# Attention stage of a decoder layer: scores of two head pairs at once, mask and minimum in one VectorE step, ring places freed in steps

**Trace summary.** One profiled execution on the slowest core, in us unless ns is written; L12 is line 12 of the kernel. 1 busy time (PEld: TensorE's weight loads), 2 busy tenths in 40 slices (PEclk: granted clock), 3 DMA queues, 4 the chain that ended last, 5 costly groups with the idle time before them and its releaser, 6 DMA issues.

```text
span 209.4 us, 2653 instructions; the slowest of 8 cores (205.5 to 209.4 us)
## 1 busy us (share of the span) xinstructions
PE 193.0 (92%) x1043; PEld 109.2 (52%) x1043; DVE 69.0 (33%) x136; ACT 74.3 (36%) x145; POOL 17.1 (8%) x29
## 2 busy tenths in 40 slices
PE   5889999999999999999999998979999999997570
PEld 1579978899999556633334345423333333332120
DVE  0399494916567321623322323053000000000013
ACT  3298399466453138504235184040111211000000
POOL 1013500000370040400000000000000000000000
PEclk9999999999999999999999999999999999999997
DMA  5999999999999999579999999999999999999911
GB/s 149 245 332 297 348 342 335 273 336 343 343 335 357 330 344 334 203 224 297 316 322 358 311 372 330 343 360 338 347 352 340 358 343 354 335 310 302 344 73 50
DMA packets 12446, 64.52 MB, mean 308 GB/s; under 512 B 1545, under 2 KB 1929, under 8 KB 6290
## 3 DMA queue, kind: packets, MB, share of 16 engines
q1 hardware_dynamic: 12128, 64.20, 91.5%
q10 hardware_dynamic: 306, 0.15, 0.3%
HBM read 64.09 MB, written 0.26 MB: 307 GB/s over the span
## 4 chain that ended last, share of the span: by engine, by line
PE 62%; DMA 23%; SPq 5%; ACT 4%; DVE 3%; issue 2%; DVEq 0%; ACTq 0%
PE bank L948 26%; DMA raw_loads<-in_w 23%; PE bank L904 20%; SPq L414 4%; PE bank L1092 3%; PE bank L899 3%; PE bank L1102 2%; PE bank L1116 1%; PE bank L1158 1%; ACT kv_then_probabilities L571 1%; PE bank L1086 1%; ACT L571 1%; DVE weight_parts L686 1%; PE bank L1137 1%; PE bank L1194 1%
## 5 line engine op out<-in xcount | busy, mean ns | idle before, releaser
L904 PE MATMUL bank<-weight_parts,x_t 128*128 128x288 f32 (+1 forms) x168 | 31.9, 346 | 0.3 <-DVE weight_parts L686 0.3
L686 DVE TENSOR_TENSOR weight_parts<-raw_loads,weight_parts 128x1024 fp32r<-128x1024 f32 (+2 forms) x25 | 27.3, 1106 | 14.4 <-ACT weight_parts L487 14.1
L904 PEld LDWEIGHTS bank<-weight_parts,x_t 128*128 128x128 f32 x168 | 28.3, 198 | 3.3 <-DVE weight_parts L686 0.5
L487 ACT ACTIVATE weight_parts<-raw_loads 128x1024 fp32r<-128x1024 f32 (+2 forms) x25 | 23.2, 941 | 10.9 <-PE bank L904 4.7
L817 DVE BATCH_NORM_STATS2 bn_statistics<-bank 128x6 f32<-128x512 f32 x2 | 1.4, 699 | 65.7 <-PE bank L948 65.7
L904 PE MATMUL bank<-x_t,weight_parts 128*128 128x384 f32 x96 | 18.1, 336 | 0.0
L904 PEld LDWEIGHTS bank<-x_t,weight_parts 128*128 128x128 f32 x96 | 17.0, 188 | 0.7
L948 PE MATMUL bank<-raw_loads,hidden_t 128*64 128x512 f32 x56 | 13.1, 599 | 3.5 <-DMA raw_loads<-in_w 3.5
L948 PE MATMUL bank<-raw_loads,x_own 128*64 128x512 f32 x64 | 16.1, 608 | 0.0
L948 PE MATMUL bank<-raw_loads,h_t 128*64 128x512 f32 x72 | 16.0, 593 | 0.0
L605 ACT ACTIVATE deviation<-deviation,eps 128x1 f32<-128x1 f32 x2 | 0.6, 294 | 39.1 <-DVE deviation L824 39.1
(11 more groups left out here) (176 smaller groups left out, 242.6 us busy)
## 6 DMA issues: line engine op xcount, KB each, us to landing
raw_loads<-in_w SPq DMA_DIRECT2D x28, 1024.0 KB, 24.1
late_raw_loads_of_ring<-in_w SPq DMA_DIRECT2D x12, 1024.0 KB, 25.6
raw_loads<-in_w SPq DMA_DIRECT2D x12, 512.0 KB, 17.0
late_raw_loads_of_x<-in_w SPq DMA_DIRECT2D x4, 1024.0 KB, 21.9
raw_loads<-in_xw SPq DMA_DIRECT2D x8, 336.0 KB, 9.4
raw_loads<-in_xw SPq DMA_DIRECT2D x8, 256.0 KB, 9.3
late_raw_loads_of_values<-in_w SPq DMA_DIRECT2D x2, 1024.0 KB, 27.3
late_raw_loads_of_keys<-in_w SPq DMA_DIRECT2D x2, 1024.0 KB, 28.8
```

What stands on the lines that cost most here:

```text
L487: ins = nc.scalar.activation(high, src, copy)
L686: nc.vector.tensor_tensor(dst, src, high.bitcast(F32), ALU.subtract).then_inc(signal, 1)
L904: ins = nc.tensor.matmul(out_, stationary(s), moving(m), start=first and n == 0, stop=last and n == 2)
```

**Old kernel.**

| | before |
|---|---|
| time, median of 3 runs | 210.72 us (210.68 to 211.44) |
| the profiled execution: span of its slowest core (core 0) | 209.4 us |
| spans of the eight cores | 205.5 to 209.4 us |
| PE busy | 193.0 us (92%) |
| VectorE busy, ScalarE busy | 69.0 us (33%), 74.3 us (36%) |
| HBM read | 64.09 MB, 307 GB/s over the span |
| chain that ended last | PE 62%, DMA 23%, sync queue 5%, ScalarE 4%, VectorE 3% |

**Task.**

```python
proj = x @ w_in                                   # q_a, kv_a, k_r, qkv_d, gates
y_a = mla_attention(q_a, kv_a, k_r, ...) @ w_o_mla   # 8 heads, 64 + 32 rotary, causal, 512 keys
o_b = dilated_attention(q, k, v)                  # 8 heads of 64, ALiBi, three dilated windows, merged
y_b = o_b @ w_o_dil
g = sigmoid(gates + b_gate)
mixed = (g[:, :, 0] * y_a + g[:, :, 1] * y_b) @ w_out
h = layer_norm(ALPHA * x + mixed, ln1_g, ln1_b)
f = square(relu(h @ w_ff1)) @ w_ff2               # hidden width 4096
return layer_norm(ALPHA * h + f, ln2_g, ln2_b)
```

**Patch.**

- The order `MIDDLE` is new: the latents come first, all gate units (z) stand behind the last latent; the rotary and MLA query transposes (`q_t`) move to around dqk 7; a dummy Exp loads ScalarE's table before dqk 7.
- `scores(n)` computes two head pairs in two banks. Odd pairs swap their heads' rows (`slot_of`), so that the four products lie in the four quarters of the PE array.
- Queries are stored negated and scaled. The causal mask is no longer added by a matmul but, like the dilated bias, by VectorE: one `tensor_tensor_reduce` adds it, writes SBUF and takes the minimum, which is the negated maximum. It replaces the scaled add (dilated only), the `reduce_max` and the scaling of the maximum.
- Of the six ring places, three are free after dqk 7, one after ukv 0 and two after ukv 1.
- `pv_out` copies two steps at once; banks of the latents and of dq_t change.

```diff
-    z.0 z.1 z.2 dq_t.0 latent.0 latent.1 scores.0 latent.2 max.0 scores.1 latent.3 ukv.0
-    exp.0 q_t.0 latent.4 max.1 scale.0 latent.5 exp.1 q_t.1 latent.6 scale.1
-    latent.7 ukv.1
-    z.3 p_t.0 z.4 p_copy.0 scores.2 z.5 z.6 max.2 pv.0 p_t.1 z.7 z_end.0 pv_out.0 p_copy.1 exp.2 scores.3 z.8 scale.2
...
+    latent.0 latent.1 dq_t.0 latent.2 scores.0 max.0 exp.0 max.1 latent.3 ukv.0 scale.0 exp.1 scale.1
+    latent.4 p_t.0 p_copy.0 scores.1 max.2 p_t.1 p_copy.1 max.3 exp.2 latent.5 scale.2 exp.3 scale.3
+    pv.0 pv.1 pv_out.0 latent.6 p_t.2 p_t.3 p_copy.2 p_copy.3 latent.7 ukv.1
+    z.0 z.1 scores.2 max.4 exp.4 max.5 pv.2 pv.3 pv_out.1 scale.4 exp.5 z.2 scale.5 z.3 z.4
+    p_t.4 p_copy.4 p_t.5 p_copy.5 scores.3 max.6 exp.6 max.7 scale.6 exp.7 z.5 scale.7 pv.4 pv.5 pv_out.2
+    to_sigmoid.0 z.6 z.7 z_end.0 p_t.6 p_copy.6 p_t.7 p_copy.7 z.8 z.9 z_t.0 pv.6 pv.7 pv_out.3
+    z.10 sigmoid.0 z.11 z.12 z.13 z.14 z.15 z_end.1 o.0 o.1 z_t.1 sigmoid.1 o.2 o.3 z_end.2
+    o.4 o.5 z_t.2 mix_b.0 o.6 o.7 z_end.3 z_t.3
...
-UKV_BANK = [2, 3, 4, 2, 3, 4, 2, 3]
+UKV_BANK = [6, 7, 5, 6, 7, 5, 6, 7]
...
+def slot_of(pair, head):
+
+    return head ^ pair % 2
...
-ORDER += _units("uq", 0, NQL) + [("uq_end", 0)] + _units("dqk", 6, KD) + [("dqk_end", 0)]
+ORDER += _units("uq", 0, NQL) + [("uq_end", 0)] + _units("dqk", 6, 7) + [("q_t", 0), ("to_exp", 0)] + _units("dqk", 7, KD)
+ORDER += [("dqk_end", 0), ("q_t", 1)]
...
+RING_FREE = {("dqk", KD - 1): AFTER_RING[0:3], ("ukv", 0): AFTER_RING[3:4], ("ukv", 1): AFTER_RING[4:6]}
+PLACE_FREE = {NRAW + s: u for u, places in RING_FREE.items() for s in places}
...
-    _late = {("dqk_end", 0): AFTER_X, ("latent", 2 * PAIRS - 1): AFTER_RING, ("pv", PAIRS - 1): AFTER_VALUES,
+    _late = {("dqk_end", 0): [*AFTER_X, *RING_FREE[("dqk", KD - 1)]], ("latent", PAIRS - 1): RING_FREE[("ukv", 0)],
+             ("latent", 2 * PAIRS - 1): RING_FREE[("ukv", 1)], ("pv", PAIRS - 1): AFTER_VALUES,
...
-                elif SLOT[n] - NRAW in AFTER_RING:
-                    sp.wait_ge(unit_done, UN[("ukv", 1)] + 1)
+                elif SLOT[n] in PLACE_FREE:
+                    sp.wait_ge(unit_done, UN[PLACE_FREE[SLOT[n]]] + 1)
...
             def maximum(g):
+
                 n, w = g % 2, DKEYS if g < PAIRS else S
-                dve.wait_ge(sc_ps, g + 1)
+                dve.wait_ge(sc_ps, g // 2 + 1)
...
-                    nc.vector.scalar_tensor_tensor(out=src, in0=bank[n][:, 0:w], scalar=DIL_SCALE, in1=bias[:, n, :],
-                                                   op0=ALU.mult, op1=ALU.add).then_inc(sc_read, 1)
...
-                link(nc.vector.reduce_max(mx[:, n:n + 1], src, AX.X))
...
-                nc.vector.tensor_scalar(nm[:, n:n + 1], mx[:, n:n + 1], -1.0 if g < PAIRS else -MLA_SCALE, None, ALU.mult).then_inc(max_set, 1)
+                    added = bias[:, n, :]
+                else:
+                    dve.wait_ge(mask_set, 1)
+                    added = mask[:, :]
+                nc.vector.tensor_tensor_reduce(out=prob[:, n, 0:w], in0=bank[n][:, 0:w], in1=added, scale=1.0, scalar=LARGEST,
+                                               op0=ALU.add, op1=ALU.min, accum_out=nm[:, n:n + 1]).then_inc(max_set, 1)
...
             def z(n, u):
                 b, k = divmod(n, KD)
                 if n == 0:
-                    pe.wait_ge(uq_read, 2)
                     pe.wait_ge(xo_set, KD)
+                if k == 0:
+
+                    pe.wait_ge(ukv_set, 2 * PAIRS - 1 + b)
...
-            def scores(g):
-                j, b = g % PAIRS, bank[g % 2]
-
-                if g == 0:
+            def scores(n):
+
+                j = 2 * n % PAIRS
+                if n == 0:
                     pe.wait_ge(qd_set, 1)
...
+                else:
+                    pe.wait_ge(max_set, 2 * n)
+                q, k, w = (qd, kd, DKEYS) if n < 2 else (qm, km, S)
...
-                    nc.tensor.matmul(b[:, :], qr3[:, j * P:(j + 1) * P], kr3[:, :], start=True, stop=False)
-                    pe.wait_ge(mask_set, 1)
-                    nc.tensor.matmul(b[:, :], identr[:, :], maskr[:, :], start=False, stop=False)
-
-                for i in range(2):
-                    head = slice(64 * i, 64 * i + 64)
-                    ins = nc.tensor.matmul(b[head, 0:w], q[head, j, :], k[head, j, :], start=g < PAIRS, stop=True)
+                    pe.wait_ge(qr_low, 1)
+                    for i in range(2):
+                        nc.tensor.matmul(bank[i][:, :], qr3[:, (j + i) * P:(j + i + 1) * P], kr3[:, :], start=True, stop=False)
+
+                for i, h in ((0, 0), (0, 1), (1, 1), (1, 0)):
+                    head, at = slice(64 * h, 64 * h + 64), 64 * slot_of(j + i, h)
+                    ins = nc.tensor.matmul(bank[i][at:at + 64, 0:w], q[head, j + i, :], k[head, j + i, :], start=n < 2, stop=True)
                 ins.then_inc(sc_ps, 1)
...
```

More of the change, by code:

```diff
@@ L45 @@
 NEG = -1e30
+LARGEST = 3e38
 ALPHA = 2.0 ** 0.25
@@ L219, in constants @@
         count += (dist >= 0) & (dist % dilation == 0) & (dist <= window)
-    t[:, AT["count"]] = np.where(count > 0, np.log(np.maximum(count, 1)), NEG)
-    t[:, AT["slope"]] = np.repeat(np.array(SLOPES, np.float32).reshape(PAIRS, 2), 64, axis=1).T
+    t[:, AT["count"]] = np.where(count > 0, -np.log(np.maximum(count, 1)), -NEG)
+    slopes = np.array([[SLOPES[2 * j + slot_of(j, i)] for i in range(2)] for j in range(PAIRS)], np.float32)
+    t[:, AT["slope"]] = np.repeat(-slopes, 64, axis=1).T
     inv = np.power(np.float32(10000.0), -np.arange(HALF, dtype=np.float32) / np.float32(HALF)).astype(np.float32)
@@ L274, in layer_kernel @@
         distance = sb("distance", [P, S], F32, early)
-        maskr = sb("causal_mask_rounded", [P, S], F32R, early)
-        identr = sb("identity_rounded", [P, P], F32R, early)
+        mask = sb("causal_mask", [P, S], F32, early)
         cst = sb("attention_constants", [P, CONST_W], F32, early)
@@ L316, in layer_kernel @@
         ss_k, dev_k, inv_k = stat[:, 4:8], stat[:, 8:12], stat[:, 12:16]
-        mx, nm, rs, rr = (stat[:, 16 + 2 * n:18 + 2 * n] for n in range(4))
+        nm, rs, rr = (stat[:, 16 + 2 * n:18 + 2 * n] for n in range(3))
+        unused = stat[:, 24:25]
         raw_in = [[sem(f"raw_in{n}_{i}") for i in range(2)] for n in range(NRAW + NLATE)]
@@ L332, in layer_kernel @@
         ukv_ps, ukv_set = sem("ukv_ps"), sem("ukv_set")
-        bias_set, sc_ps, sc_read, max_set, exp_set, p_set = (sem(n) for n in ("bias_set", "sc_ps", "sc_read", "max_set", "exp_set", "p_set"))
+        bias_set, sc_ps, max_set, exp_set, p_set = (sem(n) for n in ("bias_set", "sc_ps", "max_set", "exp_set", "p_set"))
         pt_ps, pt_set = sem("pt_ps"), sem("pt_set")
@@ L443, in tables @@
                 nc.gpsimd.tensor_tensor(fold[:, :], ident[:, 0:OWN], ident[:, OWN:P], ALU.add).then_inc(pchain, 1)
-                nc.gpsimd.tensor_copy(identr[:, :], ident[:, :]).then_inc(tab_set, 1)
                 nc.gpsimd.tensor_scalar(alpha_i[:, :], ident[:, :], ALPHA, None, ALU.mult).then_inc(tab_set, 1)
@@ L457, in dilated_bias @@
                 else:
-                    pool.wait_ge(sc_read, j - 1)
+                    pool.wait_ge(max_set, j - 1)
                 nc.gpsimd.tensor_scalar(bias[:, j % 2, :], distance[:, 0:DKEYS], const("slope")[:, j:j + 1], None, ALU.mult).then_inc(pchain, 1)
@@ L545, in dq_t @@
                 act.wait_ge(dqt_ps, 1)
-                nc.scalar.activation(qd[:, :, :].rearrange("p j n -> p (j n)"), bank[5][:, 0:PAIRS * OWN], copy).then_inc(qd_set, 1)
+                nc.scalar.activation(qd[:, :, :].rearrange("p j n -> p (j n)"), bank[0][:, 0:PAIRS * OWN], copy,
+                                     scale=-DIL_SCALE).then_inc(qd_set, 1)
             def q_t(i):
@@ L550, in q_t @@
                 if i == 0:
-                    nc.scalar.activation(qr3[0:ROPE, :], bank[5][0:ROPE, :], copy).then_inc(qr_high, 1)
-                    nc.scalar.activation(qr3[ROPE:2 * ROPE, :], bank[5][0:ROPE, :], copy).then_inc(qr_high, 1)
-                else:
-                    nc.scalar.activation(qm[:, :, :].rearrange("p j n -> p (j n)"), bank[5][:, 0:PAIRS * OWN], copy).then_inc(qm_set, 1)
+                    nc.scalar.activation(qr3[0:ROPE, :], bank[5][0:ROPE, :], copy, scale=-MLA_SCALE).then_inc(qr_high, 1)
+                    nc.scalar.activation(qr3[ROPE:2 * ROPE, :], bank[5][0:ROPE, :], copy, scale=-MLA_SCALE).then_inc(qr_high, 1)
+                else:
+                    nc.scalar.activation(qm[:, :, :].rearrange("p j n -> p (j n)"), bank[5][:, 0:PAIRS * OWN], copy,
+                                         scale=-MLA_SCALE).then_inc(qm_set, 1)
             def latent(i):
@@ L567, in exp @@
                 act.wait_ge(max_set, g + 1)
[L568 to L571, removed]
+                nc.scalar.activation(prob[:, n, 0:w], prob[:, n, 0:w], ACT.Exp, bias=nm[:, n:n + 1], scale=-1.0,
                                      accum_out=rs[:, n:n + 1]).then_inc(exp_set, 1)
@@ L579, in p_copy, with pv_out @@
```

(97 more changed lines are left out.)

**Effect.** Faster: a run takes 1.5% less time than it did.

| | before | after |
|---|---|---|
| time | 210.70 us (median of 4 runs) | 207.72 us (median of 4 runs) |
| ratio, 95% interval | 1 | 0.9853 (0.9819 to 0.9888) |
| span of the slowest core, profiled execution | 209.4 us (core 0) | 206.0 us (core 3) |
| mean span of the eight cores | 207.3 us | 205.1 us |
| DMA idle in 78 to 96 us, mean of the eight cores | 2.3 us | 0.0 us |

The change is 1.5% faster.

What follows compares the result with a forecast made beforehand. The prediction took weight transfers as the bound, the end set by the last byte's landing. From 210.72 us it took 3.9 to 4.4 us of closed gap, gave a little back, and forecast 206.8 us, range 205.3 to 209.4 us.

Steps and rivals of the forecast that it cites:

- the closed gap: Weight transfers over 84 to 96 us: loads issued earlier close a dry stretch of 3.9 to 4.4 us.
- the slack: Feed-forward end: PE gains about 1 us on each MB, so could absorb some 12 us of delay over the last 12 MB.
- The gap's place and cause: Queue dry over 84 to 96 us, 3.4 plus 0.5 us, because six loads wait for the second latent unit at 87.91 us.
- the count of supply: After the last dilated projection, net 6 MB replace 3 MB: about 8.5 us more supply, to about 93 us.
- the second latent unit ending at 90 us: Attention stage: threaded with dilated attention, behind two query transposes moved forward, this unit should end at about 90 us.
- the dry stretch that it feared from the new order: PE waits on softmax without gate filler; units 6 us or more late, 4 to 5 us dry: about 211.5 us; slower 0.07.
- the sum: Whole kernel: 210.72 us less 3.9 to 4.4 us, with a little given back, about 206.8 us.
- the shorter attention counts only by freeing places in time: Attention stage: fewer mask matmuls, four-quarter scores and fused minimum shorten chains off the final path; no separate size given.

**Why the prediction was right on the closed gap, off in one term and wrong on the slack.**

**The main cause** of the 3.0 us is the closed gap in the weight transfers. Once the last dilated projection was done, the kernel before issued 3 MB and then nothing for 17 us, and its DMA queues stood idle for 2.3 us on the mean core and 3.8 us on the slowest. Freeing three places for loads in the weight ring's memory at that point, and a fourth after the first latent unit, keeps the queues full (share 0.97 to 1.01 on all cores over 84 to 90 us). Taking this part alone out of the changed kernel cost 5.8 us (213.4 against 207.6 us, measured beside kernels before of 210.4 and 210.7 us) and brought 5.4 us of mean idle time. Adding it alone to the kernel before gave a ratio of 0.9916 where the whole change had 0.9853.

**The gap's place and cause** were read rightly, and so was the count of supply: with 6 MB issued where there had been 3 MB, the queue lasted through the stage. The prediction counted on the second latent unit ending at 90 us. It ended at 86.8 us, so the dry stretch that it feared from the new order, with latent and gate units 6 us late, did not come.

**The step that was mis-sized** is the sum, the old time of 210.72 us less the 3.9 to 4.4 us that the queue stood idle. It took the gap of core 0, the slowest core, which also had about the largest gap: share 0.44 over 84 to 90 us where the eight cores had 0.44 to 0.79. With the gaps closed, core 0 fell from 209.4 to 204.7 us and another core, 3, became the slowest with 206.0. The metric is the slowest core, so it fell by less than core 0 did: 3.4 us in the profiled spans, 3.0 us in the medians. The cores' mean fell by the mean idle time, 2.2 us for 2.3.

**The step that was wrong** is the slack. The prediction read the 34.78 us row of the chain as PE waiting, and let PE absorb some 12 us of delay. That row is the time from a load's issue to its landing. From 70 us on PE waited for loads for 3.5 us on that core. PE needs 58.6 us for the feed-forward part at a granted clock of 1.00 (measured with 60 matmuls added to the changed kernel, where no load held it up) and began it at 139.90 us: it could not end before 198.5 us, and ended at 202.7. The slack was 4.2 us on the slowest core. So the kernel before had two bounds close together, transfers and PE, and on core 1 it already ran the feed-forward part without one wait for a load. Closing the gap of 3.8 us used up nearly all of the slack of the slowest core: with step freeing alone, on a chip where the kernel before takes 210.4 us, five of the eight cores ran this part without a wait for a load, among them the slowest, from 139.53 to 199.72 us. That the time came out as near the forecast as it did is in part luck: with step freeing alone the kernel took 208.3 and 208.9 us. The same change starts the feed-forward part 7.1 us sooner, to which the prediction gave no worth of its own, and raises the slack to 8.9 us at a granted clock of 1.00 (131.73 plus 58.6 us against an end of 199.2 us on core 3; 1.4 us of it went to a clock of 0.83 over 130 to 140 us). Of 13.7 us of PE work added to the changed kernel, 3.3 us showed on a chip with slower transfers (the kernel before: 213.3 us), and no core then waited for a load in this part.

**That the shorter attention counts only by freeing places in time**, as the prediction had it, held in part. Where the kernel before takes 210.4 to 210.7 us, the whole change had a ratio of 0.9853 (0.9819 to 0.9888) and step freeing alone 0.9916 (0.9886 to 0.9947), which would leave some 1.3 us to the attention's part, as slack under PE's bound; the intervals just touch, and the two were not timed side by side there. Side by side on the chip with slower transfers they were equal (0.9965 and 0.9969), and there PE waited 2.1 to 4.1 us for loads on every core with step freeing alone. How much of the last microsecond belongs to the attention on the faster chip stays open.

The eight cores of both kernels moved 340 to 351 GB/s over 160 to 180 us at a DMA share of 0.99 to 1.01, and 332 to 336 GB/s over 25 to 68 us. The mean core had 346 GB/s over 160 to 180 us before and 345 after: behind the gap the kernel before moved its bytes no faster than the changed one, so it did not catch up on what it had missed.

**What to carry to other kernels.**

Where one tile serves several uses, free its parts as each is last read, and count in MB what the queue holds until the next place can come free. Here, in the kernel before on core 0, the DMA share stayed at about 1 for 17 us from the first issue at 68.16 us and fell to 0.04 by 89 us, and the next issue came after 20 us. Before pricing a closed gap, measure it on every core and not on the slowest alone, and find the second bound by adding up the engine's own work behind the gap. A DMA row in a chain of waits is the age of a load, not idle time of the engine that waits: 34.78 us here, where PE waited 3.5 us for loads from 70 us on. The gain was 1.5% on one chip and 0.35% on another whose cores moved 326 to 330 instead of 333 to 335 GB/s; that the rate is the cause is inferred, as no trace of the kernel before was taken there.

**What the runs showed of the hardware.**

Two head pairs of scores in four quarters of the PE array took as long as one pair had taken in two. The MLA score products of one head pair before (core 0), and of two pairs after (core 3; timeline of PE: start, us, line, operands, count):

```profile
100.70 1.08 PE L1092 MATMUL bank<-mla_keys_t,mla_queries_t 64*64 64x512 f32 x4
```

```profile
89.26 1.09 PE L1098 MATMUL bank<-mla_keys_t,mla_queries_t 64*64 64x512 f32 x8
```

Eight matmuls take 1.09 us where four took 1.08 (their ends are modelled by the profiler).

One VectorE instruction did the mask or bias, the copy out of PSUM and the minimum in the time that the reduction alone had taken: 0.558 where that took 0.553 us over 384 keys, 0.690 where it took 0.688 us over 512. A read of the accumulator of 0.08 us follows it. The kernel before on core 0, lines 774, 779 and 782 (DVE is VectorE; duration ns min/median/max, first and last start us, forms):

```profile
L774 DVE SCALAR_TENSOR_TENSOR kv_then_probabilities<-bank,q_a_then_bias x4: 547/558/559, 75.5 to 98.8; 128x384 f32<-128x384 f32 x4
L779 DVE TENSOR_REDUCE row_statistics<-kv_then_probabilities x4: 552/553/554, 76.1 to 99.3; 128x1 f32<-128x384 f32 x4
L779 DVE TENSOR_REDUCE row_statistics<-bank x4: 683/688/692, 101.8 to 116.6; 128x1 f32<-128x512 f32 x4
L782 DVE TENSOR_SCALAR row_statistics<-row_statistics x8: 153/154/154, 76.7 to 117.3; 128x1 f32<-128x1 f32 x8
```

It had besides a mask matmul of 0.40 us for each MLA head pair. The changed kernel on core 3, line 787:

```profile
L787 DVE DVE_READ_ACCUMULATOR2_ANT row_statistics<- x8: 82/84/85, 76.9 to 97.6; 128x1 f32 x8
L787 DVE CUSTOM_DVE_ANT_0 kv_then_probabilities<-bank,q_a_then_bias x4: 554/558/558, 76.4 to 82.1; 128x384 f32<-128x384 f32 x4
L787 DVE CUSTOM_DVE_ANT_0 kv_then_probabilities<-bank,causal_mask x4: 686/690/693, 90.4 to 97.0; 128x512 f32<-128x512 f32 x4
```

Behind the first layer norm some cores ran the first feed-forward matmuls at a lower granted clock: eight took 3.37 us in the changed kernel on core 3 and 1.94 us on core 1. The mean granted clock over 130 to 140 us was 0.83 on cores 0, 3 and 7, 0.66 on core 6 and 1.00 on the other four, core 1 among them. PE was busy for 8.84 of these 10 us on core 3 and 9.35 on core 1, but 8.84 on core 4 too, at 1.00. Why some cores kept their clock, with the same program on all, is not shown. The difference between cores 3 and 1 is 1.4 us of PE time, which is hidden only while PE has slack.
